# A hybrid decoder trunk on one core: gather rings of 7 and 11 slots in place of 6 and 8, the space taken from parameters and shared buffers

## The chip, the cores and the metric

The kernel runs on one core of one Trainium2 chip. The metric is device time in microseconds (us), the median of three executions. TensorE is PE, VectorE is DVE, ScalarE is ACT, GpSimd is POOL, and SyncE is SP. All data is float32.

## The reference

There are 256 tokens of width 1024 and two layers. Each layer is

```python
hn = rms_norm(h, norm1_g[layer])
proj = hn @ w_in[layer]
o_a = gdn_mixer(...)        # gated delta rule, causal convolution of 4 taps, 4 heads
o_b = s5_mixer(...)         # diagonal state space model, then gelu and z @ glu_w + glu_b
o_c = diff_attn_mixer(...)  # causal differential attention, 4 heads
h = h + concatenate([o_a, o_b, o_c]) @ w_out[layer]
h = h + peer_ffn(rms_norm(h, norm2_g[layer]), peer_wq, peer_keys, peer_u, peer_v)
```

and a last rms_norm. `peer_ffn` decides what is moved: for each token and each of 8 heads it takes the 16 best of 16,384 experts, and for each of these 128 experts it needs one row of 1024 numbers from `u_tab` and one from `v_tab`:

```python
act = gelu(einsum('bthkd,btd->bthk', u_tab[expert], xt))
return einsum('bthk,bthkd->btd', gate * act, v_tab[expert])
```

## The kernel before

**Tiles.** The tokens are two tiles of 128, which lie on the 128 partitions. With two layers this gives four blocks i = 0 to 3 (layer i // 2, tile i % 2). Each block has a mixer (norm, input projection, the three head groups, output projection, query projection and scores) and then its PEER part. A PEER part is worked off in four pairs of heads, n = 4i to 4i + 3, so there are 16 pairs of heads in all, and each has 32 gathers of u and 32 of v (`PAIR` = 32).

**The gathers.** POOL issues them all (L1618 to L1640). One gather takes 128 rows of 4 KB, one for each partition, 512 KB in all. For pair n and j = 0 to 31 POOL issues u of (n, j) and then v of (n-1, j), strictly in turn; in the last round only v is left. A u gather goes into slot q % URING, and before it is issued POOL waits until DVE has used the row that lay there (`dot_done`); a v gather goes into slot q % VRING and waits for PE (`v_used`).

**Their users.** DVE takes each u slot once (`dot`, L1217 to L1224): the product with the token's vector, summed. PE takes v in batches of four (`values`, L731 to L746): it waits until four have landed and multiplies them in two halves; `v_used` is counted up by one for each of the four, in the second half.

**The order of the work.** The mixer of block i + 1 is laid into the PEER part of block i. Each engine's program is one list, written out in advance: `Stages` runs the mixer's generators up to the present slot, which is 32 * (n % 4) + j, and each `yield place(i, k)` says at which slot the next piece comes. (For block 1 `place` spreads the slots over a longer stretch, and the first mixer has nothing to lie beside and runs alone.) So an engine never goes past an instruction that waits: all that is behind it in its list waits too. The top-16 search of the pair n + 1 (`top`) lies between the dots of pair n on DVE.

**Weights and parameters.** SP streams weight chunks of 512 KB through four slots of `wring`, in the order of `CHUNKS` (L45 to L47): input projection, output projection (its second half of inputs first), query projection. A chunk is issued when PE has used the one four before it (`chunk_done`, L382). `params` (L367 to L370) loads, once per layer, the parameters that lie on partitions (`cols`, 1085 KB), the ones that are the same for all (`rows`, 998 KB) and the keys. `cols` holds cre and cim (read once per layer in `tables`, L880) and glu, 512 KB (read by PE in `attention`, L705 and L706). `rows` holds g2, the second norm's gain, 512 KB (read by DVE at L1060, and as the last norm's gain at L1258). Users wait for `params_in` to reach 48, 16 for each transfer.

**Buffers.** On each partition a slot of a ring is 4 KB. `nat`, `qT` and `kb` are buffers of their own here; `raw` holds the convolution's input with the three last tokens of the tile before in front; `hn` holds the normed tile, later the concatenated output of the three head groups; `sa` is a scratch space whose parts serve the S5 scan, the attention's probabilities and their transposes (`pT`). `kd`, a copy of `kb`, feeds the state product that PE does once per layer in tile 0 (L636 to L640).

Of the kernel before, what the change touches and what calls it, by code (L numbers as in the profile page):

```python
# [7 lines left out]
P = 128  # L8
D = 1024
# [4 lines left out]
HEADS = 4  # L14
# [29 lines left out]

CHUNKS = [(b, half) for b in IN_COLS for half in range(2)]  # L45
CHUNKS += [(f"out{b}", half) for half in (1, 0) for b in range(4)]
# [6 lines left out]
PAIR = 2 * TOPK  # L53
URING, VRING, WRING = 6, 8, 4
END = 1.0e9


def fields(*pairs):

    at, out = 0, {}  # L60
    for name, n in pairs:
# [6 lines left out]
                     ("wab", KT * 8), ("bre", 2 * P), ("bim", 2 * P), ("cre", MT * 32), ("cim", MT * 32),  # L68
                     ("glu", 2 * 512))
ROWS, NROWS = fields(("alog", HEADS), ("dt", HEADS), ("gng", DK), ("lq1", 64), ("lk1", 64), ("lq2", 64),  # L70
                     ("lk2", 64), ("dng", DV2), ("glb", 512), ("g2", D), ("laminit", 1), ("lamrest", 1),
                     ("expoff", 1), ("pad", 1))
LEVELS = 7
# [39 lines left out]
def _build(nc, ctx, x, w_blocks, cols_d, rows_d, keys_d, u_tab, v_tab, cst_d, fin_d, out):  # L113
# [13 lines left out]
    cst = sb("cst", [P, NCST])  # L127
    rows = sb("rows", [P, NROWS])
    cols = sb("cols", [P, NCOLS])
    keysT = sb("keysT", [P, PH, NKEY])  # L130
# [5 lines left out]
    keyT = sb("keyT", [P, 3, 2, P])  # L136
    nat = sb("nat", [P, QKV])
    zbuf = sb("zbuf", [P, 256])
    zg = sb("zg", [P, 256])
    vbuf = sb("vbuf", [P, TB, 512])  # L140
    qT = sb("qT", [P, HEADS, P])
    kT = sb("kT", [P, HEADS, SEQ])
    uT = sb("uT", [P, 2, P])
    kb = sb("kb", [P, 256])
    sbd = sb("sbd", [P, 2, P])
# [3 lines left out]
    wmat = sb("wmat", [P, 2, 1056])  # L149
    small = sb("small", [P, 1344])  # L150
    uring = sb("uring", [P, URING, D])
# [26 lines left out]
    convm = gd[:, 0:3072].rearrange("p (n i) -> p n i", n=CT * CONV)  # L178
    gbc = TI
    qpT = gd[:, 1024:2048].rearrange("p (h t) -> p h t", h=PH)  # L180
    convd = keyT[:, :, :, :].rearrange("p k g t -> p (k g) t")
# [6 lines left out]
    squares = sa[:, 512:1024]  # L188
    pT = sa[:, 2048:3072].rearrange("p (g q) -> p g q", g=8)
    junk = sa[:, 0:D]  # L190
    kd = kb
# [14 lines left out]
    def tiny(n, dt=F32):  # L206
        a = sm[0]
        sm[0] += n
        assert sm[0] <= 1344, sm[0]
        return small[:, a:a + n] if dt == F32 else small[:, a:a + n].bitcast(dt)  # L210
# [5 lines left out]
    first = tiny(2 * MT).rearrange("p (r m) -> p r m", r=2)  # L216
    ab = tiny(8)
    beta, hbeta, gg, ga, gb_, ea, ngc, eg = (tiny(4) for _ in range(8))
    qkn, gss, dss = tiny(8), tiny(4), tiny(4)
# [34 lines left out]
    cst_in, fin_in, out_done = signal("cst_in"), signal("fin_in"), signal("out_done")  # L254
    params_in = signal("params_in", 48)
    w_in = [signal(f"w_in{s}") for s in range(WRING)]
# [34 lines left out]
    yT_ready = signal("yT_ready")  # L291
    glu_done = signal("glu_done")
    glu_tanh = signal("glu_tanh")
# [71 lines left out]
    @block.sync  # L365
    def _(sp):
        def params(layer):  # L367
            sp.dma_start(cols[:, :], cols_d[layer, :, :]).then_inc(params_in.sem, 16)
            sp.dma_start(rows[:, :], rows_d[layer, :, :]).then_inc(params_in.sem, 16)
            sp.dma_start(keysT[:, :, :].rearrange("p h n -> p (h n)"), keys_d[layer, :, :]).then_inc(params_in.sem, 16)  # L370

        sp.dma_start(h[:, 0, :], x[0, 0:P, :]).then_inc(x_in[0].sem, 16)
        sp.dma_start(cst[:, 0:CST["perm"][0]], cst_d[:, 0:CST["perm"][0]]).then_inc(cst_in.sem, 16)
        params(0)
        for i in range(NI):
            if i == TB:
                sp.wait_ge(*sc_done(1, 2))
                params(1)
            for c, (name, half) in enumerate(CHUNKS):
                q = i * NC + c  # L380
                if q >= WRING:
                    sp.wait_ge(chunk_done.sem, q - WRING + 1)  # L382
                sp.dma_start(wring[:, q % WRING, :, :].rearrange("p k c -> p (k c)"),
                             w_blocks[(i // TB) * NB + BLOCKS.index(name), :, 1024 * half:1024 * half + 1024]
                             ).then_inc(w_in[q % WRING].sem, 16)
                if q == 2 * WRING:
                    sp.dma_start(h[:, 1, :], x[0, P:2 * P, :]).then_inc(x_in[1].sem, 16)

        sp.wait_ge(hn2_ready.sem, NI)
        sp.dma_start(row("g2"), fin_d).then_inc(fin_in.sem, 16)  # L390
        sp.wait_ge(final_ready.sem, 1)
        sp.dma_start(out[0, 0:P, :], hn[:, :]).then_inc(out_done.sem, 16)
        sp.wait_ge(final_ready.sem, 2)
        sp.dma_start(out[0, P:2 * P, :], hnT[:, :, :].rearrange("p k t -> p (k t)")).then_inc(out_done.sem, 16)
        sp.wait_ge(out_done.sem, TB * 16)
# [3 lines left out]
    def _(pe):  # L399
# [72 lines left out]
        def mix(i):  # L472
# [11 lines left out]
            fill(i, "u", 1, M2, True)  # L484
            pe.wait_ge(*params_in(layer, 48))
            for k in range(KT):
# [211 lines left out]
        def attention(i):  # L698

            t = i % 2  # L700
            rs = rounds(i)
            yield place(i, 66.8)
            pe.wait_ge(*yT_ready(i, 1))
            mm(M2, two0, row("glb"))
            for k in range(2):  # L705
                ins = mm(M2, s5w[:, k, :], col("glu").rearrange("p (k n) -> p k n", k=2)[:, k, :], False)  # L706
            ins.then_inc(glu_done.sem, 1)
            yield place(i, 69)
            pe.wait_ge(*glu_out(i, 1))
            pe.wait_ge(*fill_act(i, 6))  # L710
            if t == 1:
                pe.wait_ge(inter_ready.sem, i // 2 + 1)
            scores_of(i, rs[0], *round_heads(i, rs[0]))
            if t == 1:
                yield place(i, 71.3)
                pe.wait_ge(att_exp.sem, rs[0] + 1)
                scores_of(i, rs[1], *round_heads(i, rs[1]))
                yield place(i, 74.3)
                pe.wait_ge(att_exp.sem, rs[1] + 1)
                turn_probs(i, rs[0], *round_heads(i, rs[0]), M3)  # L720
            yield place(i, 76.3)
            turn_probs(i, rs[-1], *round_heads(i, rs[-1]), M2)
            yield place(i, 78.2)
            pe.wait_ge(pT_ready.sem, rs[-1] + 1)
            for hd in range(HEADS):
                for kb_ in range(t + 1):
                    ins = mm(M3[:, hd * P:(hd + 1) * P], pT[:, hd * (t + 1) + kb_, :],
                             vbuf[:, kb_, hd * P:(hd + 1) * P], kb_ == 0)
            ins.then_inc(ao_done.sem, 1)
# [41 lines left out]
    def _(dve):  # L771
# [9 lines left out]
        def tables(i):  # L781

            layer = i // 2
            dve.wait_ge(*params_in(layer, 48))
            V.tensor_tensor_reduce(jk, row("lq1"), row("lk1"), 1.0, 0.0, ALU.mult, ALU.add, lsum[:, 0:1])
# [93 lines left out]
            yield 28  # L879
            cre, cim = (col(name).rearrange("p (m c) -> p m c", m=MT) for name in ("cre", "cim"))  # L880
            krb, kib = bc(kre[:, :, None], [P, MT, 32]), bc(kim[:, :, None], [P, MT, 32])
# [79 lines left out]
        def mix(i):  # L961
# [85 lines left out]
            V.reciprocal(gss, gss)  # L1047
            fence()
            V.tensor_tensor(heads64(hn[:, 0:256]), heads64(M1[:, 0:256]), bc(gss[:, :, None], [P, HEADS, DK]), ALU.mult)
            fence()  # L1050
# [8 lines left out]
            fence()  # L1059
            V.scalar_tensor_tensor(hn[:, :], h[:, t, :], rstd, row("g2"), ALU.mult, ALU.mult).then_inc(hn2_ready.sem, 1)  # L1060
            k = 109
# [187 lines left out]
        def final(t, scaled):  # L1249
# [5 lines left out]
            if t == 0:  # L1255
                dve.wait_ge(fin_in.sem, 16)
                dve.wait_ge(xp_ready.sem, NI)
            V.scalar_tensor_tensor(scaled, h[:, t, :], rstd, row("g2"), ALU.mult, ALU.mult).then_inc(final_ready.sem, 1)  # L1258

# [44 lines left out]
    def _(act):  # L1304
# [20 lines left out]
        def tables_exp(i):  # L1325
            act.wait_ge(*params_in(i // 2, 48))
            S.activation(stp, col("lst"), ACT.Exp).then_inc(step_ready.sem, 1)
# [48 lines left out]
        def mix(i):  # L1376
# [22 lines left out]
            yield place(i, 37)  # L1399
            act.wait_ge(*params_in(layer, 48))  # L1400
            for b, o in enumerate((M0, M1)):
# [28 lines left out]
            if t == 0:  # L1430
                copy(raw[:, :, 0:3], bc(zeros[:, None, 0:3], [P, CT, 3]))
            else:
                copy(raw[:, :, 0:3], raw[:, :, P:P + 3])
            S.drain()
# [16 lines left out]
            copy(zbuf[:, :], M1[:, 256:512])  # L1451
            S.drain().then_inc(fill_act.sem, 1)
            yield place(i, 49.4)
            y_copy(i, 0)
# [97 lines left out]
        def attention(i):  # L1552
# [5 lines left out]
            yield place(i, 67.3)  # L1558
            act.wait_ge(*glu_done(i, 1))
            S.activation(gtmp, M2[:, 256:512], ACT.Tanh, scale=0.25).then_inc(glu_tanh.sem, 1)  # L1560
# [164 lines left out]
```

## Time and profile before

| | before |
|---|---|
| median of three runs (lowest, highest) | 1729.62 us (1727.57, 1732.56) |
| the profiled execution, its span | 1726.7 us, 1724.9 us |
| busy: PE, DVE, ACT, POOL | 990.5, 1099.0, 301.1, 982.0 us |
| gathers of u and of v, issued by POOL | 512 and 512, 512 KB each |
| weight chunks, issued by SP | 152, 512 KB each |
| bytes moved by DMA | 626.59 MB |

The span runs from the first to the last instruction. "Busy" is an engine's own work, without waiting. The granted clock of PE was 0.778 in the mean. All numbers below are of the same profiled execution.

### The profile page before, as it was taken

The numbers are of one execution on the slowest core, as the hardware profiler recorded it, in microseconds if no ns is written. First come the engines' busy times: TensorE is split into PE (matmuls) and PEld (weight loads), VectorE is DVE, ScalarE is ACT, GpSimd is POOL, SyncE is SP. The second block draws the span as 40 slices with busy tenths as digits, with TensorE's granted clock in tenths as the row PEclk, the third lists the DMA queues.
The fourth block names the chain that finished last, engine by engine and source line by source line (L and its number), as shares of the span: only waits on it lengthen the run. The fifth ranks groups of instructions, "written<-read, shape, count | busy, mean of one in ns | idle before, by whom it ended". The sixth has DMA issues, their size and how long they took to land.

```text
span 1724.9 us, 19101 instructions
## 1 busy us (share of the span) xinstructions
PE 990.5 (57%) x5988; PEld 589.7 (34%) x5988; DVE 1099.0 (64%) x2822; ACT 301.1 (17%) x830; POOL 982.0 (57%) x1028
## 2 busy tenths in 40 slices
PE   5887378875553337887674327987664333333333
PEld 5766366542330005654351005654340000000000
DVE  6431598986455897878456766878456867575420
ACT  4432242140100004224010004314010000000000
POOL 0000246677556667457657676556567777777753
PEclk9898788997776658999776768999786666556676
DMA  7312699999999999999999999999999999999986
GB/s 263 111 49 98 225 350 374 409 409 409 409 410 398 397 374 399 409 408 397 409 409 409 385 409 409 409 409 350 411 410 409 409 409 410 409 389 409 410 333 225
DMA packets 171173, 626.59 MB, mean 363 GB/s; under 512 B 19008, under 2 KB 19008, under 8 KB 170816
## 3 DMA queue, kind: packets, MB, share of 16 engines
q0 software_dynamic: 147456, 536.94, 79.2%
q1 hardware_dynamic: 23616, 88.43, 13.6%
q8 instruction: 48, 0.79, 0.2%
q14 instruction: 53, 0.43, 0.1%
HBM read 624.24 MB, written 1.05 MB: 363 GB/s over the span
## 4 chain that ended last, share of the span: by engine, by line
DMA 28%; DVE 22%; PE 17%; issue 15%; POOL 13%; DVEq 4%; ACT 2%; POOLq 0%; ACTq 0%; SPq 0%
PE ps L401 16%; DMA vring<-in_v_tab,small 15%; DMA uring<-in_u_tab,small 12%; DVE uring L1223 10%; POOL uring L1621 6%; POOL vring L1621 6%; DVE sel L1186 1%; DVE small L1155 1%; DMA keysT<-in_keys 1%; DVE small L1166 1%; DVE small L1176 1%; DVE sel L1190 0%; DVE small L1194 0%; DVE sa L920 0%; DVE sel L1147 0%
## 5 line engine op out<-in xcount | busy, mean ns | idle before, releaser
L1223 DVE CUSTOM_DVE_ANT_0 uring<-uring,ps 128x1024 f32<-128x1024 f32 x512 | 620.0, 1218 | 367.3 <-DMA uring<-in_u_tab,small 341.3
L401 PE MATMUL ps<-vring,wmat 128*32 128x512 f32 x2048 | 393.6, 908 | 603.5 <-DMA vring<-in_v_tab,small 603.3
L1621 POOL DMA_INDIRECT uring<-in_u_tab,small x512 | 491.7, 960 | 415.4 <-DVEq L1208 197.4
L1621 POOL DMA_INDIRECT vring<-in_v_tab,small x512 | 490.1, 957 | 310.2 <-issue 141.4
L401 PEld LDWEIGHTS ps<-vring,wmat 128*32 128x32 f32 x2048 | 78.8, 143 | 851.3 <-issue 849.2
L401 PE MATMUL ps<-hnT,wring 128*128 128x128 f32 x1536 | 192.7, 284 | 8.0 <-DMA wring<-in_w_blocks 3.4
L401 PEld LDWEIGHTS ps<-hnT,wring 128*128 128x128 f32 x1536 | 182.1, 197 | 26.9 <-issue 11.3
L401 PE MATMUL ps<-wring,hnT 128*128 128x256 f32 x448 | 112.2, 402 | 4.3 <-DMA wring<-in_w_blocks 3.6
L401 PEld LDWEIGHTS ps<-wring,hnT 128*128 128x128 f32 x448 | 87.1, 202 | 30.4 <-issue 10.8
L401 PE MATMUL ps<-gd 128*128 128x128 f32 x544 | 73.5, 286 | 19.3 <-ACT gd L1308 19.3
L401 PEld LDWEIGHTS ps<-gd 128*128 128x128 f32 x544 | 68.7, 198 | 39.5 <-ACT gd L1308 23.5
L1611 ACT ACTIVATE small<-small 128x32 f32<-128x32 f32 x16 | 3.7, 229 | 442.3 <-DVEq L1232 442.3
L1308 ACT ACTIVATE gd<-ps 128x512 f32<-128x512 f32 x80 | 47.5, 596 | 147.1 <-PE ps L401 131.9
L1587 ACT ACTIVATE small<-small 128x16 f32<-128x16 f32 x32 | 6.6, 208 | 220.7 <-DVE small L1177 220.4
L401 PE MATMUL ps<-cst 128*128 128x512 f32 x80 | 44.9, 644 | 0.2 <-ACT gd L1308 0.2
L1223 DVE DVE_READ_ACCUMULATOR2_ANT small<- 128x1 f32 x512 | 42.4, 83 | 0.0
L779 DVE TENSOR_TENSOR h<-h,ps 128x1024 f32<-128x1024 f32 x4 | 4.9, 1218 | 57.3 <-PE ps L401 57.3
L404 PE MATMUL ps<-cst,hn 128*128 128x128 f32 x64 | 13.8, 388 | 44.5 <-ACT hn L1308 40.5
L401 PE MATMUL ps<-sa,cz 128*32 128x128 f32 x256 | 35.3, 298 | 3.9 <-DVEq L928 3.9
L401 PEld LDWEIGHTS ps<-sa,cz 128*32 128x32 f32 x256 | 29.6, 121 | 11.2 <-issue 9.6
L910 DVE TENSOR_TENSOR sa<-sa,phase_c 128x512 f32<-128x512 f32 x16 | 11.1, 694 | 30.8 <-PE ps L401 30.5
L404 PEld LDWEIGHTS ps<-cst,hn 128*128 128x128 f32 x64 | 11.4, 206 | 53.9 <-ACT hn L1308 28.6
(279 smaller groups left out, 1092.9 us busy)
## 6 DMA issues: line engine op xcount, KB each, us to landing
wring<-in_w_blocks SPq DMA_DIRECT2D x152, 512.0 KB, 7.6
uring<-in_u_tab,small POOLq DMA_INDIRECT x512, 8.5
vring<-in_v_tab,small POOLq DMA_INDIRECT x512, 8.5
cols<-in_cols SPq DMA_DIRECT2D x2, 1085.0 KB, 7.7
rows<-in_rows SPq DMA_DIRECT2D x2, 998.0 KB, 10.4
h<-in_x SPq DMA_DIRECT2D x2, 512.0 KB, 5.1
keysT<-in_keys SPq DMA_DIRECT2D x2, 512.0 KB, 11.8
cst<-in_cst SPq DMA_DIRECT2D x1, 776.0 KB, 5.1
```

Of the source, the lines that this page charges most:

```text
L401: return nc.tensor.matmul(o, a, b, start=start, stop=True, skip_group_check=True)
L404: return nc.tensor.transpose(o, a, ident)
L779: V.tensor_tensor(h[:, t, :], h[:, t, :], yp, ALU.add).then_inc(y_read.sem, 1)
L910: V.tensor_tensor(A, bub, ph_c, ALU.mult)
L1155: V.max_index(si[:, hd, a, 8:16], sv[:, hd, a, 8:16], scur2[:, hd, a, :])
L1166: V.max_index(tp[:, hd, 0:8], tv[:, hd, 0:8], cand1[:, hd, :])
L1176: V.max_index(tp[:, hd, 8:16], tv[:, hd, 8:16], cand2[:, hd, :])
L1186: V.tensor_tensor(onehot.rearrange("p g k n -> p (g k) n"), bc(ab_f[:, :, None], [P, 64, TOPK]), bc(iota[:, None, :], [P, 64, TOPK]), ALU. ...
L1223: V.tensor_tensor_reduce(row_, row_, xp, 1.0, 0.0, ALU.mult, ALU.add, dots[:, j:j + 1]).then_inc(dot_done.sem, 1)
L1308: return S.activation(dst, src, ACT.Copy, scale=scale)
L1587: S.activation(gate[:, hd, :], gate[:, hd, :], ACT.Exp, accum_out=gz[:, hd:hd + 1])
L1621: nc.gpsimd.indirect_dma_start(dst, None, table, bass.IndirectOffsetOnAxis(ap=index, axis=0)).then_inc(done.sem, 16)
```

## The change

Two constants and the places that make room for them:

- `URING` is 7 instead of 6 and `VRING` 11 instead of 8, four slots of 4 KB more on each partition.
- glu is no longer held in `cols`. It is a chunk of the weight ring, in each of the four mixers, behind k1 and ahead of the output projection. PE reads it there and frees it through `chunk_done`; `glu_done` is gone, and ACT waits for `chunk_done`.
- g2 is no longer held in `rows`. SP loads it in each mixer into `sa[:, 2048:3072]`, behind the chunk (out3, 1) and after waiting for `ao_done`, and DVE waits for `g2_in` before it reads it. The last norm's gain goes to the same place.
- cre and cim are loaded once per layer into `sa[:, 1024:1536]`, in a transfer of their own. `params_in` counts to 64.
- `nat` lies in `raw`, `kb` (and so `kd` and `inter0`) in `hn[:, 0:256]`, `qT` in `hn[:, 512:1024]`. Because `nat` overwrites `raw`, ACT keeps the last three tokens in `tail`, once per layer. Because `kd` lies in `hn`, DVE in tile 0 waits for `state_done` before it writes `hn[:, 0:256]`.

```diff
-CHUNKS = [(b, half) for b in IN_COLS for half in range(2)]
+CHUNKS = [(b, half) for b in IN_COLS for half in range(2)] + [("glu", 0)]
-URING, VRING, WRING = 6, 8, 4
+URING, VRING, WRING = 7, 11, 4
+HELD_COLS = COLS["cre"][0]
+HELD_ROWS = ROWS["g2"][0]
-    rows = sb("rows", [P, NROWS])
-    cols = sb("cols", [P, NCOLS])
+    rows = sb("rows", [P, HELD_ROWS])
+    cols = sb("cols", [P, HELD_COLS])
-    nat = sb("nat", [P, QKV])
-    qT = sb("qT", [P, HEADS, P])
-    kb = sb("kb", [P, 256])
+    nat = raw.rearrange("p c t -> p (c t)")[:, 0:QKV]
+    kb = hn[:, 0:256]
+    qT = heads4(hn[:, 512:1024])
+    g2 = sa[:, 2048:3072]
+    c_out = sa[:, 1024:1536].rearrange("p (r m c) -> p r m c", r=2, m=MT)
...
         def params(layer):
-            sp.dma_start(cols[:, :], cols_d[layer, :, :]).then_inc(params_in.sem, 16)
-            sp.dma_start(rows[:, :], rows_d[layer, :, :]).then_inc(params_in.sem, 16)
+            sp.dma_start(cols[:, :], cols_d[layer, :, 0:HELD_COLS]).then_inc(params_in.sem, 16)
+            sp.dma_start(sa[:, 1024:1536], cols_d[layer, :, HELD_COLS:HELD_COLS + 512]).then_inc(params_in.sem, 16)
+            sp.dma_start(rows[:, :], rows_d[layer, :, 0:HELD_ROWS]).then_inc(params_in.sem, 16)
...
+                if name == "glu":
+                    src = cols_d[i // TB, :, COLS["glu"][0]:COLS["glu"][1]]
+                else:
+                    src = w_blocks[(i // TB) * NB + BLOCKS.index(name), :, 1024 * half:1024 * half + 1024]
...
+                if (name, half) == ("out3", 1):
+                    sp.wait_ge(*ao_done(i, 1))
+                    sp.dma_start(g2, rows_d[i // TB, :, HELD_ROWS:NROWS]).then_inc(g2_in.sem, 16)
...
             mm(M2, two0, row("glb"))
+            w = chunk_in(i, "glu", 0)
             for k in range(2):
-                ins = mm(M2, s5w[:, k, :], col("glu").rearrange("p (k n) -> p k n", k=2)[:, k, :], False)
-            ins.then_inc(glu_done.sem, 1)
+                ins = mm(M2, s5w[:, k, :], w[:, 2 * k:2 * k + 2, :].rearrange("p k c -> p (k c)"), False)
+            ins.then_inc(chunk_done.sem, 1)
...
+            if t == 0:
+                dve.wait_ge(state_done.sem, layer + 1)
             V.tensor_tensor(heads64(hn[:, 0:256]), heads64(M1[:, 0:256]), bc(gss[:, :, None], [P, HEADS, DK]), ALU.mult)
...
-            V.scalar_tensor_tensor(hn[:, :], h[:, t, :], rstd, row("g2"), ALU.mult, ALU.mult).then_inc(hn2_ready.sem, 1)
+            dve.wait_ge(*g2_in(i, 16))
+            V.scalar_tensor_tensor(hn[:, :], h[:, t, :], rstd, g2, ALU.mult, ALU.mult).then_inc(hn2_ready.sem, 1)
...
-                copy(raw[:, :, 0:3], raw[:, :, P:P + 3])
+                copy(raw[:, :, 0:3], tail)
...
+            if t == 0:
+                copy(tail, raw[:, :, P:P + 3])
```

## Rows read from the trace of the kernel before

**Rows 1.** The page: GB/s moved by DMA in 40 equal slices

```profile
GB/s 263 111 49 98 225 350 374 409 409 409 409 410 398 397 374 399 409 408 397 409 409 409 385 409 409 409 409 350 411 410 409 409 409 410 409 389 409 410 333 225
```

**Rows 2.** Windows: length, busy us (instructions) by engine, PE clock, DMA share, GB/s

```profile
198.00:300.00 102.00, 68.99 (x446) 59.63 (x450) 85.55 (x223) 30.73 (x96) 55.73 (x57) 0.80 0.95 353
...
530.00:550.00 20.00, 6.83 (x36) 1.31 (x32) 9.85 (x19) 0.00 (x0) 12.79 (x14) 0.67 1.00 383
...
590.00:660.00 70.00, 25.18 (x114) 5.03 (x115) 62.95 (x203) 4.61 (x10) 47.60 (x51) 0.55 0.99 375
...
780.00:810.00 30.00, 23.85 (x169) 15.67 (x172) 27.21 (x72) 14.89 (x46) 20.33 (x22) 0.96 1.01 392
...
970.00:990.00 20.00, 6.47 (x32) 1.36 (x32) 16.54 (x48) 0.51 (x4) 13.89 (x15) 0.66 0.95 357
...
1170.00:1210.00 40.00, 29.37 (x201) 18.82 (x200) 35.74 (x86) 16.84 (x51) 27.00 (x28) 0.92 0.95 347
1210.00:1530.00 320.00, 138.28 (x713) 52.53 (x711) 205.13 (x502) 16.22 (x36) 222.74 (x234) 0.68 1.03 410
1530.00:1540.00 10.00, 3.64 (x16) 0.69 (x16) 6.87 (x18) 0.51 (x4) 7.57 (x9) 0.50 0.91 322
...
1656.00:1713.00 57.00, 22.48 (x132) 5.04 (x136) 2.27 (x8) 0.23 (x1) 26.84 (x29) 0.71 0.80 288
```

**Rows 3.** Timeline of the tail: start us, us, what, idle before and its releaser

```profile
1662.27 1.92 PE L401 MATMUL ps<-vring,wmat 128*32 128x512 f32 x16 [1.39 <-DMA vring<-in_v_tab,small]
...
1671.69 3.37 PE L401 MATMUL ps<-vring,wmat 128*32 128x512 f32 x16 [7.49 <-DMA vring<-in_v_tab,small]
...
1675.84 0.94 POOL L1621 DMA_INDIRECT vring<-in_v_tab,small  x1 [4.53 <-PE ps L401]
...
1706.95 0.94 POOL L1621 DMA_INDIRECT vring<-in_v_tab,small  x1 [0.30 <-issue]
1712.83 3.28 PE L401 MATMUL ps<-vring,wmat 128*32 128x512 f32 x16 [6.73 <-DMA vring<-in_v_tab,small]
```

**Rows 4.** Timeline of POOL: three gathers that it issued late

```profile
532.21 0.94 POOL L1621 DMA_INDIRECT vring<-in_v_tab,small  x1 [5.87 <-PE ps L401]
...
971.85 0.94 POOL L1621 DMA_INDIRECT vring<-in_v_tab,small  x1 [3.70 <-issue]
...
1165.50 0.94 POOL L1621 DMA_INDIRECT vring<-in_v_tab,small  x1 [4.23 <-PE ps L401]
```

**Rows 5.** Timeline of the first mixer; first row from the chain of waits

```profile
2.60 10.12 DMA keysT<-in_keys
...
11.67 1.28 ACT L1327 ACT_TABLE_LOAD   x1
...
131.10 1.06 PE L401 MATMUL ps<-vbuf,sa 128*128 128x128 f32 x8
...
139.89 0.66 PE L401 MATMUL ps<-zbuf,kb 128*128 128x128 f32 x4
...
141.42 0.18 DVE L1047 RECIPROCAL small<-small 128x4 f32<-128x4 f32 x1 [3.78 <-ACT small L1521]
...
145.35 12.36 PE L401 MATMUL ps<-wring,hnT 128*128 128x256 f32 x48 [0.69 <-ACT hnT L1308]
149.11 36.65 SPq L383 DMA_DIRECT2D wring<-in_w_blocks  x16
...
164.99 1.28 DVE L1060 SCALAR_TENSOR_TENSOR hn<-h,small,rows 128x1024 f32<-128x1024 f32 x1
```

**Rows 6.** DMA issues of 200:300 (first two) and 400:500: KB, median us to landing

```profile
wring<-in_w_blocks SPq DMA_DIRECT2D x19, 512.0 KB, 7.6
uring<-in_u_tab,small POOLq DMA_INDIRECT x44, 8.2
...
wring<-in_w_blocks SPq DMA_DIRECT2D x12, 512.0 KB, 7.5
vring<-in_v_tab,small POOLq DMA_INDIRECT x34, 13.2
```

More of the change, by code:

```diff
@@ L69 @@
                      ("glu", 2 * 512))
+HELD_COLS = COLS["cre"][0]
 ROWS, NROWS = fields(("alog", HEADS), ("dt", HEADS), ("gng", DK), ("lq1", 64), ("lk1", 64), ("lq2", 64),
-                     ("lk2", 64), ("dng", DV2), ("glb", 512), ("g2", D), ("laminit", 1), ("lamrest", 1),
-                     ("expoff", 1), ("pad", 1))
+                     ("lk2", 64), ("dng", DV2), ("glb", 512), ("laminit", 1), ("lamrest", 1),
+                     ("expoff", 1), ("pad", 1), ("g2", D))
+HELD_ROWS = ROWS["g2"][0]
 LEVELS = 7
@@ L149, in _build @@
     wmat = sb("wmat", [P, 2, 1056])
-    small = sb("small", [P, 1344])
+    small = sb("small", [P, 1376])
     uring = sb("uring", [P, URING, D])
@@ L208, in tiny @@
         sm[0] += n
-        assert sm[0] <= 1344, sm[0]
+        assert sm[0] <= 1376, sm[0]
         return small[:, a:a + n] if dt == F32 else small[:, a:a + n].bitcast(dt)
@@ L217, in _build @@
     ab = tiny(8)
+    tail = tiny(3 * CT).rearrange("p (c t) -> p c t", c=CT)
     beta, hbeta, gg, ga, gb_, ea, ngc, eg = (tiny(4) for _ in range(8))
@@ L254, in _build @@
     cst_in, fin_in, out_done = signal("cst_in"), signal("fin_in"), signal("out_done")
-    params_in = signal("params_in", 48)
+    params_in = signal("params_in", 64)
+    g2_in = signal("g2_in", 16)
     w_in = [signal(f"w_in{s}") for s in range(WRING)]
@@ L291, in _build @@
     yT_ready = signal("yT_ready")
-    glu_done = signal("glu_done")
     glu_tanh = signal("glu_tanh")
@@ L382, in _ @@
                     sp.wait_ge(chunk_done.sem, q - WRING + 1)
-                sp.dma_start(wring[:, q % WRING, :, :].rearrange("p k c -> p (k c)"),
-                             w_blocks[(i // TB) * NB + BLOCKS.index(name), :, 1024 * half:1024 * half + 1024]
+                if name == "glu":
+                    src = cols_d[i // TB, :, COLS["glu"][0]:COLS["glu"][1]]
+                else:
+                    src = w_blocks[(i // TB) * NB + BLOCKS.index(name), :, 1024 * half:1024 * half + 1024]
+                sp.dma_start(wring[:, q % WRING, :, :].rearrange("p k c -> p (k c)"), src
                              ).then_inc(w_in[q % WRING].sem, 16)
+                if (name, half) == ("out3", 1):
+                    sp.wait_ge(*ao_done(i, 1))
+                    sp.dma_start(g2, rows_d[i // TB, :, HELD_ROWS:NROWS]).then_inc(g2_in.sem, 16)
                 if q == 2 * WRING:
@@ L389, in _ @@
         sp.wait_ge(hn2_ready.sem, NI)
-        sp.dma_start(row("g2"), fin_d).then_inc(fin_in.sem, 16)
+        sp.dma_start(g2, fin_d).then_inc(fin_in.sem, 16)
         sp.wait_ge(final_ready.sem, 1)
@@ L484, in mix @@
             fill(i, "u", 1, M2, True)
-            pe.wait_ge(*params_in(layer, 48))
+            pe.wait_ge(*params_in(layer, 64))
             for k in range(KT):
@@ L783, in tables @@
             layer = i // 2
-            dve.wait_ge(*params_in(layer, 48))
+            dve.wait_ge(*params_in(layer, 64))
             V.tensor_tensor_reduce(jk, row("lq1"), row("lk1"), 1.0, 0.0, ALU.mult, ALU.add, lsum[:, 0:1])
@@ L879, in tables @@
             yield 28
-            cre, cim = (col(name).rearrange("p (m c) -> p m c", m=MT) for name in ("cre", "cim"))
+            cre, cim = c_out[:, 0], c_out[:, 1]
             krb, kib = bc(kre[:, :, None], [P, MT, 32]), bc(kim[:, :, None], [P, MT, 32])
@@ L1257, in final @@
                 dve.wait_ge(xp_ready.sem, NI)
-            V.scalar_tensor_tensor(scaled, h[:, t, :], rstd, row("g2"), ALU.mult, ALU.mult).then_inc(final_ready.sem, 1)
+            V.scalar_tensor_tensor(scaled, h[:, t, :], rstd, g2, ALU.mult, ALU.mult).then_inc(final_ready.sem, 1)
         def final_first():
@@ L1325, in tables_exp @@
         def tables_exp(i):
-            act.wait_ge(*params_in(i // 2, 48))
+            act.wait_ge(*params_in(i // 2, 64))
             S.activation(stp, col("lst"), ACT.Exp).then_inc(step_ready.sem, 1)
@@ L1399, in mix @@
             yield place(i, 37)
-            act.wait_ge(*params_in(layer, 48))
+            act.wait_ge(*params_in(layer, 64))
             for b, o in enumerate((M0, M1)):
@@ L1558, in attention @@
             yield place(i, 67.3)
-            act.wait_ge(*glu_done(i, 1))
+            act.wait_ge(*chunk_done(i, AT["glu", 0] + 1))
             S.activation(gtmp, M2[:, 256:512], ACT.Tanh, scale=0.25).then_inc(glu_tanh.sem, 1)
```

## The prediction

> **What bounds the kernel now.** I read the page's row of GB/s first [rows 1]: from the eighth slice to the 38th it stands at or near 409, whatever the engines do. Cut into stretches [rows 2], the quiet ones show 409 to 410 GB/s at a DMA share of 1.03 (1210 to 1530 us), while DVE is busy 205 of 320 us and PE 138. So from 300 to 1656 us the transfers bound the kernel: a transfer of 512 KB (524,288 bytes) costs 524,288 / 410,000 = 1.28 us, and an engine or a ring matters only where it lets the rate fall. The other rows of [rows 2] are those falls. The DMA time lost in a stretch is its length times (1 - GB/s / 410): 198:300 14.2 us, 530:550 1.3, 590:660 6.0, 780:810 1.3, 970:990 2.6, 1170:1210 6.1, 1530:1540 2.1, 1656:1713 17.0. The six in the middle make 19.4 us. Before 198 us there is no gather (the first mixer runs alone); after 1713 us only the last norm and store are left. The change touches neither chain.
>
> **The tail, 1656 to 1713 us** (v gathers alone). PE takes v in batches of four. Its last eight batches begin between 1662.27 and 1712.83, seven steps in 50.56 us [rows 3]. With 8 slots the fourth gather of batch k reuses a slot of batch k-2, and so do the first three: from the start of batch k-2 it takes 4.15 us to the first gather that it releases (1671.69 to 1675.84), three more issues of 0.94 + 0.30 = 1.24 us until the fourth is issued (3.73), and 5.88 us until PE starts on it (1706.95 to 1712.83). That is 13.76 us per two batches; the trace has (1712.83 - 1671.69) / 3 = 13.71. With 11 slots only the fourth gather of batch k needs batch k-2, by its first slot; the first three need batch k-3. The loop becomes 4.15 + 5.88 = 10.03 us. Eight issues of POOL take 9.95, eight transfers 10.24, so the DMA decides: 5.12 us a batch. The first of the eight batches waits on transfers that are queued at full rate already and stays. Seven steps: 35.8 us instead of 50.56, **-14.7 us**. The other end: if the gathers land as slowly as beside a busy queue (8.2 us, [rows 6]), the loop is 12.35 us, seven steps take 43.2, and the gain is 7.3. I take the former: in the tail the queue isn't full, POOL at 1.24 us hardly outruns a DMA at 1.28. More than the 17.0 us lost there can't come back, and the DMA's own rate excludes more than 14.7 in these seven steps.
>
> **The falls in the middle.** POOL issues u and v strictly in turn, so either ring stops both. What a deeper ring gives depends on who stopped.
> - 198:300 and 590:660: DVE is busy 85.6 of 102 and 63.0 of 70 us, it is the bound of the stretch and does not get faster. One more u slot lets DMA run one pair (u and v) further ahead: 2 x 1.28 = 2.6 us each, **-5.2**. Bounds 0 (DVE simply takes the same time and the pair is lost at its end) and 20.2, the whole loss.
> - 530:550 and 780:810: PE was late in freeing v slots; POOL stood 5.87 us before its v gather at 532.21 [rows 4]. Three more slots cover 3 x 2.56 = 7.7 us. Nearly all of 2.6 comes back, **-2.3** (0 to 2.6).
> - 1170:1210: it begins with 4.23 us of waiting for PE (1165.50), which the v slots cover, and goes on with DVE busy 35.7 of 40 us, where one pair helps: **-4.0** of 6.1 (2.6 to 6.1).
> - 970:990 and 1530:1540: before the v gather at 971.85 POOL stood 3.70 us with no releaser named; I have no slot that explains it. It will come again, and only what is queued ahead of it helps. More slots allow a longer queue, but POOL at 1.24 refills it slowly where no weights are streamed. Half of 4.7, **-2.3** (0 to 4.7).
>
> Sum for both rings outside the tail: 5.2 + 2.3 + 4.0 + 2.3 = **-13.8 us**, bounds -2.6 and -34.
>
> **What pays for the slots.** glu and g2 (512 KB each) come once per mixer instead of once per layer: 8 transfers instead of 4. The first mixer's two fall where DMA has room and replace two at the start; the other six replace two. Four more in the saturated part: 4 x 1.28 = **+5.1 us**. Bounds 0 (if they fell only into falls of the rate) and 5.1.
>
> **The parts that I cost at nothing.**
> - Start: 1 MB less stands ahead of the keys, which land at 2.60 + 10.12 = 12.72 [rows 5]. But ACT, whose exponential is the first user on the way, loads a table from 11.67 to 12.95. A gain of 0 to 0.3 us; I take 0. The extra DMA of cre/cim costs SP one issue of about 0.4 us in a queue that has time.
> - glu as a chunk of the weight ring, after k1: it is requested when PE is done with k0's first half (place 59) and used at place 66.8. A place is one pair, 2.56 us: 20 us for a landing of 7.5 or 7.6 [rows 6]. The out chunks behind it are requested one chunk later and are used from place 91. If that cover went, PE would stand the missing part, with its values() queued behind it.
> - g2: SP now waits for ao_done and then issues g2; queued behind it are the second halves of out and all of wq. They can't start earlier anyway: in the first mixer ao_done comes at about 132.2 (131.10 + 1.06), the output projection begins at 145.35, and SP's next issue is at 149.11 [rows 5]. g2 is needed by DVE at 164.99, 33 us after ao_done; later mixers have 21.8 places, 56 us or more. Cost 0; were it late, DVE would stand with all dots behind it.
> - DVE waits for state_done before it writes hn, since kd now lies there: PE ended those four matmuls at 140.55 (139.89 + 0.66), and DVE came, held by ACT, at 141.42. Cost 0, cover 0.9 us, twice in the run. Behind the wait stand the dots.
> - ACT copies `tail` twice; one small ACT instruction each while the DMA bounds. nat in raw, kb and qT in hn add no instruction.
>
> **The sum.** -14.7 - 13.8 + 5.1 = -23.4 us. The profiled execution took 1726.7 us (span 1724.9 and 1.8 around it), so 1703.3. It lies 2.9 us under the median of the three timed runs, 1729.62; on that scale the forecast is **1706 us**.
>
> **Rivals.**
> 1. Only the tail gains. Through the middle POOL's 1.24 us per issue plus its pauses is so near the DMA's 1.28 that no longer queue ever builds, and DVE takes in both its stretches what it took. For it: DVE's shares in [rows 2]. Against: where weights are streamed the queue does build (landing 13.2 us, [rows 6]). -14.7 + 5.1 = -9.6: 1720 us.
> 2. The rate never falls again after 300 us: -19.4, the pair at the start doubled to -5.2, tail -14.7, +5.1: -34, 1695 us. Against it: DVE's 63 of 70 us.
> 3. The tail's landing grows to 8.2 us, since four more v queue there: -7.3 - 13.8 + 5.1 = -16: 1714 us.
> 4. The change doesn't do what it says: the slots are there, but POOL and DVE keep the pace, and the tail gives 7.3 only: -7.3 + 5.1 = -2: 1727 us.
> 5. Slower: more gathers queued ahead of the weight chunks. If four more gathers delay each chunk by 4 x 1.28 = 5.1 us, it lands after 12.6 instead of 7.5 us. PE wants 22 chunks in places 38 to 62, one per 2.8 us; with four slots and some 2.6 us until a chunk is used up, the ring delivers one per 3.8 us, so the fills end 22 us late in each of three mixers. The v ring covers 7.7 of it; 14 x 3 = 43 us remain, and with the tail (-14.7) and the transfers (+5.1) that is +33: 1763 us. It decides from a landing of about 4 x 2.8 - 2.6 = 8.6 us. Against it: the chunks landed after 7.6 us with gathers at 8.2, and after 7.5 with gathers at 13.2 [rows 6]: they don't feel how long the other queue is.
>
> The Trainium skill ("DMA: Bandwidth & Descriptors", Queues, rings and completion order) says that each DMA engine goes round-robin between the queues it has work for, a packet at a time. By that rule a chunk shares with one gather at a time and rival 5 can't happen, and the sum stays; the trace agrees, by the two pairs of landings above. By a single queue served in order, rival 5's price would hold.
>
> **How the numbers follow.** Forecast 0.55, its own range 1699 to 1713. Rival 1 0.18, rival 2 0.10, rival 3 0.08, rival 4 0.04, rival 5 0.05. The range 1695 to 1721 takes in the first three rivals and leaves out rivals 4 and 5 and edges of the others, some 0.2. This kernel can tell about 0.3% (5.2 us, so below 1724.4) from no change. Faster: the forecast, rival 2, nearly all of rivals 1 and 3: 0.88. Within 0.3%: rival 4 and edges: 0.07. Slower: 0.05.
>
> **What would show it.** The tail: PE's last batches spaced 5.1 us and the rate near 409 until 1690 (right), or batches more than 6 us apart (wrong). The transfers: weight-queue bytes up by 2.1 MB, 156 wring issues. The middle: falls in the rate at 530, 780 and 1165 gone, those in DVE's stretches shortened by one pair. Rival 5 would show in a landing of wring above 8.6 us and PE idle before its fills. A DVE idle before L1060's successor with g2 as releaser, or SP's waits moved ahead of the out chunks, would make the costs taken as nothing wrong.

## The result and the profile after

| | before | changed |
|---|---|---|
| median (lowest, highest) | 1730.93 us (1727.57, 1733.17), 8 runs | 1680.42 us (1677.78, 1683.46), 8 runs |
| the profiled execution, its span | 1726.7 us, 1724.9 us | 1680.0 us, 1678.2 us |

The ratio is 0.971, with a 95% interval of 0.9698 to 0.9723. The kernel became faster by 50 us; 24 were forecast, and the time lies below the range. The sign was right and the size was not.

The page of the changed kernel, GB/s in 40 slices, answers [rows 1]:

```profile
GB/s 237 122 63 113 179 381 363 419 418 419 420 418 420 418 379 373 419 419 419 419 419 420 419 420 419 419 418 396 412 419 419 420 419 420 419 420 419 420 363 286
```

Two things are to be seen. Most of the single falls of [rows 1] (398, 397, 397, 385, 389) are gone, as forecast. And the level between them is another one: 419 to 420 where it was 409 to 410. Nothing in the forecast moves that level. The windows, which answer [rows 2] (length, busy us and instructions of PE, PEld, DVE, ACT, POOL, clock, DMA share, GB/s):

```profile
198.00:300.00 102.00, 69.14 (x458) 58.43 (x458) 87.77 (x229) 30.75 (x96) 59.89 (x61) 0.82 0.95 365
300.00:580.00 280.00, 159.08 (x962) 88.97 (x962) 193.96 (x493) 42.70 (x108) 186.77 (x195) 0.80 1.03 419
580.00:655.00 75.00, 28.70 (x136) 7.95 (x128) 67.84 (x216) 6.91 (x18) 50.49 (x53) 0.63 0.97 371
655.00:1150.00 495.00, 347.52 (x2221) 221.31 (x2222) 353.20 (x864) 110.74 (x316) 322.92 (x333) 0.83 1.03 419
1150.00:1200.00 50.00, 37.55 (x232) 23.13 (x232) 42.02 (x97) 18.04 (x53) 34.37 (x37) 0.83 1.00 394
1200.00:1520.00 320.00, 137.80 (x712) 48.90 (x710) 212.78 (x519) 15.54 (x38) 233.70 (x243) 0.63 1.03 419
```

The DMA share in the quiet stretches is 1.03 before and after. The 16 DMA engines were fully busy in both and moved 2.4% more per us in one. So it isn't that idle time was filled: each transfer took less DMA time (the first set below shows it on the gathers' own packets). Over the 1,300 to 1,400 us in which the transfers are the bound, 2.4% is some 31 to 34 us.

The tail, timeline of the changed kernel (start us, us, engine and instruction, idle before and releaser), answers [rows 3]:

```profile
1628.66 0.94 POOL L1640 DMA_INDIRECT vring<-in_v_tab,small  x1 [5.31 <-PE ps L414]
1629.27 1.92 PE L414 MATMUL ps<-vring,wmat 128*32 128x512 f32 x16 [1.36 <-DMA vring<-in_v_tab,small]
...
1634.25 2.91 PE L414 MATMUL ps<-vring,wmat 128*32 128x512 f32 x16 [3.06 <-DMA vring<-in_v_tab,small]
...
1640.00 3.64 PE L414 MATMUL ps<-vring,wmat 128*32 128x512 f32 x16 [2.84 <-DMA vring<-in_v_tab,small]
...
1644.99 3.64 PE L414 MATMUL ps<-vring,wmat 128*32 128x512 f32 x16 [1.35 <-DMA vring<-in_v_tab,small]
...
1660.85 3.64 PE L414 MATMUL ps<-vring,wmat 128*32 128x512 f32 x16 [2.71 <-DMA vring<-in_v_tab,small]
...
1665.76 3.60 PE L414 MATMUL ps<-vring,wmat 128*32 128x512 f32 x16 [1.27 <-DMA vring<-in_v_tab,small]
```

The last eight batches of v lie 36.5 us apart in seven steps (1665.76 - 1629.27), 5.2 us each, where [rows 3] has 50.6 us.

The landing times in 400:500 of the changed kernel answer [rows 6]:

```profile
wring<-in_w_blocks SPq DMA_DIRECT2D x16, 512.0 KB, 7.8
vring<-in_v_tab,small POOLq DMA_INDIRECT x35, 18.4
uring<-in_u_tab,small POOLq DMA_INDIRECT x35, 18.2
```

The gathers queue longer (18.4 us where it was 13.2), and the weight chunks still land after 7.8.

### The profile page after: what moved, and what is told of

Its sections match the earlier page's. It is cut to its first block, busy times and chain, and to the rows that moved or that the text cites. A ratio compares the mean times of both kernels' runs of the same rounds, so it can differ in the third digit from the quotient of the medians.

```text
span 1678.2 us, 19109 instructions
## 1 busy us (share of the span) xinstructions
PE 991.5 (59%) x5988; PEld 589.3 (35%) x5988; DVE 1098.0 (65%) x2822; ACT 301.7 (18%) x832; POOL 988.7 (59%) x1028
## 3 DMA queue, kind: packets, MB, share of 16 engines
q1 hardware_dynamic: 25056, 90.53, 14.2%
## 4 chain that ended last, share of the span: by engine, by line
DMA 36%; DVE 20%; PE 16%; issue 14%; POOL 9%; DVEq 3%; ACT 2%; ACTq 0%; POOLq 0%; SPq 0%
DMA uring<-in_u_tab,small 19%; DMA vring<-in_v_tab,small 16%; PE ps L414 16%; DVE uring L1240 9%; POOL vring L1640 5%; POOL uring L1640 4%; DVE sel L1203 1%; DVE small L1172 1%; DVE small L1193 0%; DVE small L1183 0%; ACT gd L1325 0%; DVE sel L1207 0%; DVE small L1211 0%; PE ps L417 0%; DVE sel L1186 0%
## 5 line engine op out<-in xcount | busy, mean ns | idle before, releaser
L414 PEld LDWEIGHTS ps<-wring,hnT 128*128 128x128 f32 x448 | 86.4, 200 | 27.8 <-issue 9.9
L414 PE MATMUL ps<-gd 128*128 128x128 f32 x544 | 73.0, 285 | 19.3 <-ACT gd L1325 19.3
L414 PEld LDWEIGHTS ps<-raw,gd 128*128 128x128 f32 x224 | 27.4, 197 | 4.7 <-issue 2.5
```

The costliest lines, as they stand in the source:

```text
L414: return nc.tensor.matmul(o, a, b, start=start, stop=True, skip_group_check=True)
```

## The experiments

What else the change moves was one line that I had read and passed over, and that the diff shown above leaves out: `small` grows from 1344 to 1376 floats, 128 bytes on each partition, and the three rings lie directly behind it. In the built programs `uring` begins at byte 153,728 of each partition before and at 137,472 in the changed kernel (16,512 bytes more, in both, than the sizes of the buffers ahead of it add up to: 137,216 and 120,960). A slot is 4,096 bytes, so all slots of a kernel have the same place within 256 bytes: 128 above a multiple of 256 before, exactly on one after. That is **theory A**: the start address of the rows that a gather writes sets the full rate. **Theory B**: the rate rose because more gathers are queued.

### First set: the address against the slots

`before_p128` and `before_p64` are the kernel before with the rings moved by 128 and by 64 bytes:

```diff
-    small = sb("small", [P, 1344])
+    small = sb("small", [P, 1376])      # before_p128; 1360 in before_p64
```

> The kernel before with 32 unused floats more in `small`, so that all three rings begin 128 bytes higher in each partition (153,856 in place of 153,728: a multiple of 256, where it was 128 above one); nothing else differs. Theory A (the start address of a gather's 4 KB row modulo 256 sets the DMA's full rate, 410 GB/s against 420): the quiet stretches show 420 GB/s, and some 1300 us at 420 in place of 410 make 30 us less: about 1700 us, ratio 0.983. Theory B (the rate rose because more gathers are queued): 410 GB/s and the time of the kernel before, ratio 1.000.

> The kernel before with the rings 64 bytes higher (192 above a multiple of 256). Theory A as a rule of 256 bytes: still off the boundary, so 410 GB/s and ratio 1.000. If another boundary counts (128 bytes would leave the kernel before fast already, 512 is not met by the changed kernel either, it lies 256 above a multiple of 512), the rate here falls below 410. Theory B: ratio 1.000.

`after_p128` is the changed kernel moved off the boundary, `after_6_8` the changed kernel with the old rings:

```diff
-    small = sb("small", [P, 1376])
+    small = sb("small", [P, 1408])      # after_p128
-URING, VRING, WRING = 7, 11, 4
+URING, VRING, WRING = 6, 8, 4           # after_6_8
```

> The changed kernel with 32 unused floats more in `small`, so that the rings begin 128 bytes above a multiple of 256, as in the kernel before. Theory A: the quiet stretches fall to 410 GB/s, and the time is that of my forecast's mechanisms alone: 1706 to 1712 us, ratio 0.988. Theory B: 420 GB/s and 1680 us, ratio 0.971.

> The changed kernel with the rings back at 6 and 8 slots; the streamed glu and g2, the shared buffers and the start address (a multiple of 256) stay. Theory A: 420 GB/s in the quiet stretches, so the kernel before less 30 us plus the 5 us of four more transfers: 1705 us, ratio 0.986; the slots alone are then worth 25 us. Theory B: 410 GB/s and 1735 us, ratio 1.003.

| kernel | rings | start above a multiple of 256 | median us | ratio (95% interval) |
|---|---|---|---|---|
| before | 6, 8 | 128 | 1731.3 | 1 |
| before_p64 | 6, 8 | 192 | 1733.1 | 1.0008 (0.9998, 1.0019) |
| before_p128 | 6, 8 | 0 | 1703.5 | 0.9846 (0.9828, 0.9863) |
| after_p128 | 7, 11 | 128 | 1711.9 | 0.9886 (0.9869, 0.9902) |
| after_6_8 | 6, 8, with the rest of the change | 0 | 1706.5 | 0.9853 (0.9836, 0.9869) |
| changed | 7, 11 | 0 | 1680.4 | 0.9710 (0.9698, 0.9723) |

Theory B is refuted from both sides: with 18 slots off the boundary the rate falls back, and with 14 slots on it the rate rises. One quiet stretch of each, in windows, first before_p64 (192 above):

```profile
1210.00:1510.00 300.00, 133.66 (x696) 51.02 (x688) 189.76 (x456) 16.10 (x36) 208.09 (x220) 0.69 1.03 409
```

before_p128 (0 above), the same stretch:

```profile
1210.00:1510.00 300.00, 127.39 (x669) 45.53 (x672) 198.64 (x493) 15.02 (x34) 214.26 (x224) 0.66 1.03 418
```

after_p128 (128 above), with three windows of the stretch at 590 to 660 us, which is taken up in the last part:

```profile
600.00:610.00 10.00, 3.55 (x16) 0.68 (x16) 9.24 (x34) 0.51 (x4) 7.56 (x9) 0.67 0.93 339
...
640.00:650.00 10.00, 3.34 (x16) 0.68 (x16) 9.49 (x20) 0.00 (x0) 5.92 (x7) 0.67 0.93 317
650.00:660.00 10.00, 3.90 (x21) 1.23 (x22) 7.74 (x20) 4.11 (x6) 6.65 (x7) 0.59 0.95 331
...
1230.00:1530.00 300.00, 120.03 (x636) 41.50 (x636) 194.75 (x479) 14.79 (x33) 210.88 (x224) 0.64 1.03 409
```

after_6_8 (0 above), the stretch of the first two:

```profile
1210.00:1510.00 300.00, 131.46 (x688) 50.05 (x686) 196.57 (x484) 15.02 (x34) 216.00 (x225) 0.68 1.02 417
```

The address alone is worth 1731.3 - 1703.5 = 27.8 us with the old rings and 1711.9 - 1680.4 = 31.5 us with the new ones. What I had forecast, the rings with what pays for them, is the rest: 1731.3 - 1711.9 = 19.4 us off the boundary, 1703.5 - 1680.4 = 23.1 us on it.

The pages also show where the time went. They give the time of each queue's packets as a share of the span of 16 engines; `q0` is POOL's gathers, with as many packets and bytes in every kernel. Before, before_p128, changed and after_p128, in this order:

```profile
q0 software_dynamic: 147456, 536.94, 79.2%
...
q0 software_dynamic: 147456, 536.94, 78.9%
...
q0 software_dynamic: 147456, 536.94, 79.1%
...
q0 software_dynamic: 147456, 536.94, 79.3%
```

With the spans of 1724.9, 1699.9, 1678.2 and 1713.0 us this makes 1366, 1341, 1327 and 1358 us. On the boundary the same packets take 25 us less with the old rings and 31 us less with the new ones: nearly the whole of what the address is worth is time of the gathers' own transfers.

### Second set: which slots pay, and what a transfer costs

Only the two constants differ from the changed kernel in the first three; the fourth loads g2 three times in a row.

```diff
-URING, VRING, WRING = 7, 11, 4
+URING, VRING, WRING = 7, 8, 4          # after_7_8; 6, 11 in after_6_11; 8, 10 in after_8_10
...
                     sp.dma_start(g2, rows_d[i // TB, :, HELD_ROWS:NROWS]).then_inc(g2_in.sem, 16)
+                    sp.wait_ge(*g2_in(i, 16))     # after_g2x3 alone, from here
+                    sp.dma_start(g2, rows_d[i // TB, :, HELD_ROWS:NROWS]).then_inc(g2_in.sem, 16)
+                    sp.wait_ge(*g2_in(i, 32))
+                    sp.dma_start(g2, rows_d[i // TB, :, HELD_ROWS:NROWS]).then_inc(g2_in.sem, 16)
...
-            dve.wait_ge(*g2_in(i, 16))
+            dve.wait_ge(*g2_in(i, 48))
```

> The changed kernel with 7 u slots and only 8 v slots, all else and the alignment kept. The kernel with 6 and 8 took 1706.5 us, with 7 and 11 1680.4: 26 us for the four slots. My forecast gave the one u slot 5.2 us (two stretches bound by DVE) and half of 4.0, so some 7 us: 1699 us, ratio 0.981. The rival, that the fourth u slot is worth nothing because DVE takes in its stretches what it takes: 1706 us, ratio 0.985.

Measured: 1698.9 us, ratio 0.9816 (0.9799 to 0.9832). One u slot is worth 7.6 us by the medians and 6.4 by the ratios. Differences of this kind are known to some 4 us, since each ratio has an interval of about 3 us to either side.

> The changed kernel with 6 u slots and 11 v slots. By the forecast the three v slots carry the tail (14.7 us) and the falls of the rate where PE is late (2.3 and half of 4.0): 1706.5 - 19 = 1688 us, ratio 0.975, and the tail's last eight batches of v stand 5.2 us apart. The rival gives the v slots all of the 26 us: 1680 us, ratio 0.971.

Measured: 1687.2 us, ratio 0.9752 (0.9736 to 0.9769). Three v slots are worth 19.3 us. The two add up to 26.9 us, and both together measure 26.1: within what can be told, they don't help each other. The tail of after_6_11, first and last of the eight batches:

```profile
1633.41 3.32 PE L414 MATMUL ps<-vring,wmat 128*32 128x512 f32 x16 [1.34 <-DMA vring<-in_v_tab,small]
...
1669.79 3.64 PE L414 MATMUL ps<-vring,wmat 128*32 128x512 f32 x16 [1.26 <-DMA vring<-in_v_tab,small]
```

That is 36.4 us for the seven steps, as in the changed kernel. In after_7_8, with a seventh u slot but eight v slots, they take 52.4 us (1629.21 to 1681.64): the gain in the tail is the v slots' alone.

> The changed kernel with its 18 slots split 8 and 10. In the tail the fourth gather of a batch then needs the second v slot of the batch two before and one issue more: 4.15 + 1.24 + 5.88 = 11.3 us per two batches, 5.6 each, 4 us more in seven steps than with 11. Two stretches are bound by DVE, where one more u slot lets the DMA run a pair (2.5 us) further ahead, and half of that in a third: 6 us less. Together 1678 us, ratio 0.970. If the u slot is worth nothing: 1684 us, ratio 0.973.

Measured: 1677.9 us, ratio 0.9689 (0.9673 to 0.9705). The seven steps of the tail take 41.0 us (1622.98 to 1664.02 in its timeline), where 5.6 us a batch had given 39.4. The median is 2.5 us under the changed kernel's, as expected, but the intervals of the two ratios overlap; it is the fastest kernel of this study and not clearly faster than the changed one.

> The changed kernel, with g2 loaded three times in a row in each mixer (SP waits for each, DVE for the last): eight more transfers of 512 KB. The first mixer's two fall where DMA has room. If a transfer in the full stretch costs its own time at 420 GB/s, 1.25 us, six cost 7.5 us: 1688 us, ratio 0.975. If they are taken up by the falls of the rate, less than 4 us: below 1684 us.

Measured: 1687.4 us, ratio 0.9745 (0.9729 to 0.9762), 7.0 us above the changed kernel by the medians, 6.1 by the ratios. Six transfers in the full stretch cost 1.0 to 1.2 us each: about their own time. The uncertainty of some 4 us in the difference would allow half of that as well. The waiting that SP does for them added nothing that the trace shows: DVE stood before none of its four reads of g2.

### Third set: how the address counts

```diff
-    small = sb("small", [P, 1376])
+    small = sb("small", [P, 1384])         # after_p32; 1440 in after_p256
+    gap = sb("gap", [P, 32])               # after_w128 alone, ahead of wring
```

> The changed kernel with 8 unused floats more in `small`: the rings begin 32 bytes above a multiple of 256. Rows so far: 0 above gives 420 GB/s, 128 and 192 above give 409 to 410. If any start off the boundary costs one access more per row (17 in place of 16), this is as slow as 128 above: 1711 us, ratio 0.989. If the loss grows with the distance from the boundary, about a quarter of it: 1688 us, ratio 0.975.

Measured: 1713.7 us, ratio 0.9908 (0.9888 to 0.9927). The kernel before took 1728.8 us in this set, 2.5 us less than in the first, so across the sets it is the ratios that are compared. 32 bytes off the boundary cost as much as 128 (0.9886); the loss does not grow with the distance. A full stretch:

```profile
1230.00:1530.00 300.00, 122.16 (x634) 41.55 (x633) 194.59 (x479) 14.79 (x33) 212.12 (x223) 0.61 1.03 409
```

> The changed kernel with 64 unused floats more in `small`: the rings begin at a multiple of 512 (the changed kernel's lie 256 above one). If 256 bytes are the boundary: no change, 1680 us, ratio 0.971. If a row on a boundary of 512 is faster again, the quiet stretches show more than 420 GB/s.

Measured: 1678.8 us, ratio 0.9709 (0.9690 to 0.9728). A boundary of 512 brings nothing more:

```profile
1200.00:1500.00 300.00, 129.08 (x674) 45.88 (x672) 198.53 (x489) 15.02 (x34) 218.39 (x229) 0.66 1.03 419
```

> The changed kernel with 128 unused bytes between vring and wring: only the weight ring is moved off the boundary. The gathers carry 537 of 629 MB, the weight chunks some 82, and of these a quarter falls into the first mixer. If the loss is each transfer's own, it is 31.5 us x 61 / 600 = 3 us: 1683 us, ratio 0.973. If one unaligned stream slows all: 1700 us or more.

Measured: 1680.8 us, ratio 0.9712 (0.9692 to 0.9732). An unaligned weight stream doesn't slow the gathers. Whether it costs its own 3 us can't be told from the times at this size of the interval. The pages show no such cost: the packets of SP's queue, as many in both, took 13.9% of the engines' span here and 14.2% in the changed kernel.

> The 18 slots split 9 and 9. Against 8 and 10 (1677.9 us) the tail loses 1.24 / 2 us in each of seven steps, 4.3 us, and one more pair in DVE's stretches gives up to 5: 1678 us, ratio 0.969, between 1675 and 1682. This shows where the exchange of v for u slots stops paying.

Measured: 1683.1 us, ratio 0.9733 (0.9714 to 0.9752), 5 us more than with 8 and 10 by the medians and 7.6 by the ratios (0.9733 against 0.9689, whose intervals don't meet): above the range that I had expected. The seven steps of the tail take 47.0 us (1621.38 to 1668.42), where some 43.7 were worked out. The v slot given up costs 6.0 us in the tail, and the ninth u slot gives less than that.

## Why the prediction was wrong, point by point

**The step that failed** stands in its first paragraph: "a transfer of 512 KB (524,288 bytes) costs 524,288 / 410,000 = 1.28 us". I read 410 GB/s off the quiet stretches of [rows 2] and took it as the same for both kernels, without a reason. It was a property of this kernel's addresses. The same stretches of the same kernel with 128 unused bytes ahead of the rings show 418, and the time falls by 27.8 us. A term of that size was missing from the sum, and the range had no rival that held it. Rival 2 ("the rate never falls again") kept the same ceiling, so its 1695 us was not low enough either. The missing term was in the change itself: `small` is enlarged directly ahead of the rings, and the sum of all sizes ahead of them decides where they start.

**The tail** was right in the main. Forecast 35.8 us for the seven steps, measured 36.5, a gain of 14.1 us where 14.7 was said. That it is so near is in part luck: 35.8 was worked out at the old rate, and in after_p128, at that rate, the steps take 37.6 (1662.98 to 1700.58), a gain of 13.0. In neither kernel was the DMA full through the tail, as "the DMA decides" had it. The rate over the seven steps is 362 GB/s in the changed kernel and 351 in after_p128; in the changed kernel it is 284 GB/s from 1629 to 1640, behind POOL's 5.31 us of waiting for PE (1628.66), and 419 from 1640 to 1650. The seven steps are 1.5 and 1.7 us longer than their 28 transfers at the full rate of each kernel. For one and two v slots fewer the same loop had the sign right and the size too small (41.0 for 39.4 us, 47.0 for 43.7).

**The falls where PE is late, and POOL's pauses**: right in what became of them, not proved in their cause. The stretches 300:580, 655:1150 and 1200:1520 run at 419 GB/s. POOL's longest wait without a releaser is 1.9 us (3.7 before), so this execution had no pause like the one at 971.85 [rows 4]. "It will come again" was wrong: in the nine traces with nine or more v slots the longest such wait is 0.9 to 1.9 us, in the five with eight it is 2.1 to 3.9, and in before_p64 and after_7_8 the longest lies at the same place of the program (975.25 and 954.23). So it goes with the length of the v ring; what POOL waits for there is not shown. The waits of POOL in the changed kernel, whole execution (us in total, times, longest us):

```profile
POOL uring L1640 <- DVE small L1240: 167.2, 128, 5.9
POOL vring L1640 <- issue: 138.3, 442, 1.9
...
POOL vring L1640 <- PE ps L414: 14.1, 21, 5.3
```

Before, POOL's v gathers waited 128.6 us for PE and its u gathers 80.6 us for DVE. With eleven v slots PE hardly holds POOL any more, and it is u that POOL waits for (167.2 us).

**DVE's stretches**: the worth of a u slot in total came out as said (7.2 us by the forecast's terms, 7.6 measured), but its place did not, so that agreement is no proof of the terms. In the first stretch the loss fell from 14.2 us (at 410) to 13.4 (at 420); in the second it did not fall but stands at 75 x (1 - 371 / 420) = 8.8 us, where 6.0 was before. In after_p128, at the old rate, it isn't smaller either: the three windows shown lose 1.7 + 2.3 + 1.9 = 5.9 us by themselves, as much as the whole stretch before. DVE is busy 67.8 of 75 us there, and a faster DMA can only wait longer for it. With the old rings on the boundary (after_6_8) the same 75 us run at 368 GB/s and lose 9.3, so the slots gave some 0.5 us of my 2.6 in that stretch. The u slot's worth lies elsewhere, and the runs don't separate where.

**What pays for the slots**: +5.1 us forecast. The six transfers of after_g2x3 cost 1.0 to 1.2 us each, so the unit price was about right. The four real ones, after_6_8 against before_p128, measure 2.9 us by the medians and 1.2 by the ratios; with an uncertainty of some 4 us, 5.1 lies within it and 0 does too.

**The whole sum at the old rate**, the transfers that pay for the slots included: -23.4 us forecast, -19.4 measured (after_p128). The difference of 4 us has the size of what the second stretch didn't give (2.6) and the tail gave less (13.0 in place of 14.7), and is hardly more than the ratio's interval of 2.9.

**The parts taken as nothing** were right. In the timeline of the changed kernel's first mixer, against [rows 5]:

```profile
12.91 0.21 ACT L1344 ACTIVATE small<-cols 128x8 f32<-128x8 f32 x1
...
101.26 1.88 PE L414 MATMUL ps<-wring,sa 128*128 128x512 f32 x4
...
132.25 0.33 SPq L398 DMA_DIRECT2D sa<-in_rows  x1
...
139.95 1.11 PE L414 MATMUL ps<-zbuf,hn 128*128 128x128 f32 x4
...
141.49 0.18 DVE L1061 RECIPROCAL small<-small 128x4 f32<-128x4 f32 x1 [3.78 <-ACT small L1540]
```

The start gained nothing that counts: ACT's exponential, which the table load that ended at 12.95 allowed before, runs at 12.91. PE reads glu from the ring without a wait. SP issues g2 at 132.25 (132.2 was said), and DVE's new wait for the state product, over at 141.06, is covered by ACT until 141.49. It was the same in the other mixers: over all four, DVE never stood before it wrote `hn` (L1065) or read g2 (L1077), and PE never stood for glu.

**Rival 5** did not come, for the reason given: the weight chunks landed after 7.8 us beside gathers at 18.4. With this the trace agrees with the rule of the Trainium skill that the prediction names ("DMA: Bandwidth & Descriptors", Queues, rings and completion order), that each DMA engine takes turns between its queues.

**Why 256 bytes.** The Trainium skill ("DMA: Bandwidth & Descriptors", How a descriptor splits into AXI transactions) says that a descriptor is split into transactions of 256 bytes, and that a transaction must start from an address aligned to 256 bytes, so that a descriptor which starts off it has its first transaction start at the boundary below. It tells this of bytes that are read; the rings are what a gather writes, and that the rule holds there too is my reading. An estimate by it: a row of 4,096 bytes would take 17 transactions in place of 16, at any distance from the boundary. The trace agrees in form: 32, 128 and 192 bytes off cost the same, and 512 is no better than 256. It doesn't agree in size if each transaction cost the same: that would be 6%, and 420 against 410 is 2.4%. The same section counts a transaction in beats of 32 bytes, and an estimate by beats doesn't fit in form: a row would take 129, 132 and 134 in place of 128 at 32, 128 and 192 bytes off, 0.8, 3.1 and 4.7%, where the loss was the same. This rule bore on the change, and I had not held the rings' addresses against it.

**Open** are: why 2.4% and not 6%; whether the u rows, the v rows or both must begin on the boundary, since no run moved one of these rings alone; whether the weight ring's own transfers gain anything from it that is too small for these runs; and what POOL waits for in its pauses of 2 to 4 us.

## What to carry to other kernels

When the transfers are the bound, read the level of the quiet stretches as a number that can be changed, and look where the buffers start: a buffer ahead of the rings that grew by 128 bytes was worth 28 to 31 us here, more than the 19 to 23 us of four slots with what pays for them. Before predicting an edit to the memory plan, work out the start address of every DMA target in both kernels. Depth for a ring goes first to the one whose last slot stands in the loop of the tail (v here, 19 us for three slots), then to the one whose user is the bound for a while (u, 7.6 us for one).

## What the runs showed of the hardware

Gathers of 4,096-byte rows whose targets begin on a multiple of 256 bytes ran at 417 to 420 GB/s in full stretches; with targets 32, 128 or 192 bytes above one they ran at 409 to 410, at a DMA share of 1.02 to 1.03 in both cases. The gathers' packets took 1341 and 1327 us of the 16 engines on the boundary and 1366 and 1358 us off it. Queued gathers went from a landing of 13.2 to 18.4 us without moving that of the weight chunks in the other queue (7.5 and 7.8 us).
